# Modulation matmuls alternated over four column strips of the TensorE array

### What does this kernel compute?

```python
mod = jax.nn.silu(c) @ w_ada + b_ada
sh1, sc1, g1, sh2, sc2, g2 = jnp.split(mod[:, None, :], 6, axis=-1)
hn = rmsnorm(x, ln1_g) * (1.0 + sc1) + sh1
z = hn @ w_in
... # four head groups: gated linear attention, RG-LRU, stick-breaking attention, short convolution
x = x + g1 * mix
h2 = rmsnorm(x, ln2_g) * (1.0 + sc2) + sh2
x = x + g2 * (jnp.square(jax.nn.relu(h2 @ mlp_w1)) @ mlp_w2)
```

### What does the change do?

A `w_ada` unit now holds one k tile (128 rows) of four column groups of 256 columns. Eight units (the eight k tiles) make one of six groups m of 1024 columns. The four matmuls of a unit write to four different strips, from partitions 0, 32, 64 and 96 on, each accumulating over the eight units. The read-out comes once for four column groups: one ScalarE copy of 128 partitions, two transposes of 128 x 128 instead of eight of 2 x 128, two additions by VectorE. `mod_bank` is set to zero once at the start. The number of units, their size and the steps at which they run stay.

```diff
-    for q in range(8):
-        plan += modulation(q)
+    for q in range(8):
+        plan += pair(q)
+        plan += {3: [("modrow", 0)], 5: [("modt", 0)], 7: [("modrow", 1)]}.get(q, [])
...
-        at(b + 7, *rows(10 + g))
-        at(b + NG, *turned(10 + g))
+        if g in (1, 5):
+            at(b + 7, ("modrow", 2 + g // 4))
+            at(b + NG, ("modt", 2 + g // 4))
...
-    late_parts = {0: rows(16, 17), 1: turned(16, 17) + rows(18, 19), 2: turned(18, 19) + [("modfin", 1)]}
+    late_parts = {0: [("modrow", TAIL_MOD)], 1: [("modt", TAIL_MOD), ("modfin", 1)]}
...
-        def mod_sums(q):
-            at = 2 * P * (q // 4 % 2)
-            return mod_bank[mod_part(q), at:at + 2 * P]
+        def mod_half(m):
+            at = 2 * P * (m % 2)
+            return mod_bank[:, at:at + 2 * P]
...
-                act.activation(mod_rows(q)[rows, :], mod_sums(q), ACT.Copy).then_inc(row_ok, 1)
+                act.activation(mod_rows(m), mod_half(m), ACT.Copy).then_inc(row_ok, 1)
...
+            dve.memset(mod_bank[:, :], 0.0).then_inc(mod_zero, 1)
...
-                w = raw[slot][:, 0:UNIT].rearrange("p (k n) -> p k n", k=4)
-                for i in range(4):
-                    ins = pe.matmul(mod_sums(q), cond[:, 4 * half + i, :], w[:, i, :], start=(half == 0 and i == 0),
-                                    stop=(half == 1 and i == 3))
+                elif k == 0:
+
+                    pe.wait_ge(row_ok, m)
+                w = raw[slot][:, 0:UNIT].rearrange("p (j n) -> p j n", j=MODQ)
+                for j in range(MODQ):
+                    ins = pe.matmul(mod_half(m)[32 * j:32 * j + 2, :], cond[:, k, :], w[:, j, :], start=(k == 0), stop=(k == MOD_UNITS - 1))
...
-                for i in range(2):
-                    ins = pe.transpose(b[:, 2 * i:2 * i + 2], mod_rows(q)[rows, i * P:(i + 1) * P], ident[rows, rows])
+                for i in range(2):
+                    ins = pe.transpose(b[:, i * P:(i + 1) * P], mod_rows(m)[:, i * P:(i + 1) * P], ident)
...
-        w_ada=i["w_ada"][0].reshape(2, 4, P, 24, 2 * P).transpose(3, 0, 2, 1, 4).reshape(48, P, D_MODEL),
+        w_ada=i["w_ada"][0].reshape(KT, P, NMOD, D_MODEL).transpose(2, 0, 1, 3).reshape(NMOD * KT, P, D_MODEL),
```

More of the change, by code:

```diff
@@ L111 @@
 NO = len(OWN_MAIN)
-TAIL_MODS = (16, 20)
+MODQ = 4
+MOD_UNITS = 8
+NMOD = 6
+TAIL_MOD = 4
 NG = len(PRE_MAIN)
@@ L140, in gates @@
         at(slot, ("gate", s, 0), ("gate", s, 1), ("rgtanh", s), ("rgux", s))
[L142 to L147, removed]
     def pair(q):
         return [("mod", 2 * q), ("mod", 2 * q + 1)]
-    def turned(*qs):
-        return [("modt", q) for q in qs]
     def norm(row, slot):
@@ L164, in schedule @@
     for q in range(8):
-        plan += modulation(q)
+        plan += pair(q)
+        plan += {3: [("modrow", 0)], 5: [("modt", 0)], 7: [("modrow", 1)]}.get(q, [])
         plan += squares.get(q, [])
-    plan += [("modt", 7)] + [("split",) + m[0:3] for m in OWN_MAIN[0:2]] + [("modfin", 0)]
+    plan += [("modt", 1)] + [("split",) + m[0:3] for m in OWN_MAIN[0:2]] + [("modfin", 0)]
     for k in range(KT):
@@ L170, in schedule @@
         if k == 3:
-            plan += pair(8) + rows(8)
+            plan += pair(8)
     plan += [("hk", "own", KT)] + pair(9) + [("params",)]
     plan += [("split",) + m[0:3] for m in OWN_MAIN[2:4]]
-    at(2, *rows(9), *turned(8, 9))
     at(5, ("xload", 0))
@@ L252, in schedule @@
     at(end, ("rgexp", "own"), ("rgu", "own"), ("lrT", last))
-    at(end, ("y", last), *pair(TAIL_MODS[0]))
+    at(end, ("y", last), *pair(16))
     at(end + 1, ("rgsqrt", "own"), ("rgscan", "own"), ("bmul",), ("D", last), ("kd", last), ("ofin",))
@@ L260, in schedule @@
         at(slot + 3, ("osp", row), ("osp", row + 1))
-    for i, n in enumerate(range(2 * TAIL_MODS[0] + 2, 2 * TAIL_MODS[1])):
+    for i, n in enumerate(range(MOD_UNITS * TAIL_MOD + 2, MOD_UNITS * (TAIL_MOD + 1))):
         at(end + 1 + i // 2, ("mod", n))
@@ L284, in schedule @@
         plan.append(("hid", f))
-        plan += {1: [("modrow", 20), ("modrow", 21)], 2: [("modt", 20)], 4: [("mod", 44)], 6: modulation(22)[1:], 8: [("mod", 46)], 10: modulation(23)[1:],
-                 12: [("modt", 23), ("modfin", 2)]}.get(f, [])
+        plan += {4: [("mod", 44)], 6: [("mod", 45)], 8: [("mod", 46)], 10: [("mod", 47), ("modrow", 5)], 12: [("modt", 5), ("modfin", 2)]}.get(f, [])
     for d in range(KT):
@@ L434, in build @@
         act_chain, dve_chain, pool_chain, ss_part = sem("act_chain"), sem("dve_chain"), sem("pool_chain"), sem("ss_part")
-        silu_c, c8_ok, lam_a, init_ok, mod_ok, scc_out = (
-            sem("silu_c"), sem("c8_ok"), sem("lam_a"), sem("init_ok"), sem("mod_ok"), sem("scc_out"))
+        mod_zero, silu_c, c8_ok, lam_a, init_ok, mod_ok, scc_out = (
+            sem("mod_zero"), sem("silu_c"), sem("c8_ok"), sem("lam_a"), sem("init_ok"), sem("mod_ok"), sem("scc_out"))
         sq_ok, sum_ok, rms_ok, t_ok, hi_ok, lo_ok = (
@@ L468, in halves_of, with mod_rows @@
             return h_odd if s not in ("own", "smp") and s % 2 else h_even
-        def mod_part(q):
-            return slice(32 * (q % 4), 32 * (q % 4) + 2)
-        def mod_sums(q):
-            at = 2 * P * (q // 4 % 2)
-            return mod_bank[mod_part(q), at:at + 2 * P]
-        def mod_rows(q):
-            return la[:, 0:2 * P] if q < 10 else o[:, ROW_A, 0:2 * P] if q < TAIL_MODS[0] else (
+        def mod_half(m):
+            at = 2 * P * (m % 2)
+            return mod_bank[:, at:at + 2 * P]
+        def mod_rows(m):
+            return la[:, 0:2 * P] if m < 2 else o[:, ROW_A, 0:2 * P] if m < TAIL_MOD else (
                 kv[(PIECE_NO[NPRE - 1] + 1) % 2][:, 2 * N:2 * N + 2 * P])
@@ L749, in csilu, with modrow @@
                 act.activation(cond[:, :, :], cond[:, :, :], ACT.Silu).then_inc(silu_c, 1)
[L751 to L757, removed]
+            def modrow(m):
+                act.wait_ge(mod_done, MOD_UNITS * (m + 1))
+                if m:
+                    act.wait_ge(full, filled(("modt", m - 1)))
+                if m >= TAIL_MOD:
                     act.wait_ge(full, filled(("av", UNITS[-1].n - HEADS)))
-                rows = mod_part(q)
-                act.activation(mod_rows(q)[rows, :], mod_sums(q), ACT.Copy).then_inc(row_ok, 1)
+                act.activation(mod_rows(m), mod_half(m), ACT.Copy).then_inc(row_ok, 1)
             def split(*key):
@@ L1020, in modfin @@
             def modfin(part):
-                read_out(dve, ("modt", MOD_PARTS[part][1] // 2 - 1))
+                read_out(dve, ("modt", MOD_PARTS[part][1] // 8 - 1))
                 if part < 2:
@@ L1030, in modfin, with modt @@
                 dve.wait_ge(mod_ok, part + 1)
-            def modt(q):
-                b = full_bank(("modt", q))
+            def modt(m):
+                b = full_bank(("modt", m))
                 dve.wait_ge(cst_in, 32)
+                sums = b[:, 0:2 * P].rearrange("p (i j r) -> p j i r", i=2, j=MODQ)
+                cols = slice(2 * MODQ * m, 2 * MODQ * (m + 1))
+                bias = prm[:, R_BADA + cols.start:R_BADA + cols.stop].rearrange("p (j i) -> p j i", i=2)
                 for c in range(2):
-                    ins = dve.tensor_tensor(modT[:, c, 2 * q:2 * q + 2], b[:, 0:4].rearrange("p (n c) -> p c n", c=2)[:, c, :],
-                                            prm[:, R_BADA + 2 * q:R_BADA + 2 * q + 2], ALU.add)
+                    ins = dve.tensor_tensor(modT[:, c, cols].rearrange("p (j i) -> p j i", i=2), sums[:, :, :, c], bias, ALU.add)
                 done(ins)
@@ L1292, in residual @@
                     dve.wait_ge(xres_in, 16)
-                    read_out(dve, ("modt", (2 * KT + step[1]) // 2))
+                    read_out(dve, ("modt", 2 * KT // 8))
                 elif step[0] == "prj" and step[1] == 0:
@@ L1365, in mod @@
             def mod(n):
-                (slot, use), (q, half) = RAW_AT["mod", n], divmod(n, 2)
+                (slot, use), (m, k) = RAW_AT["mod", n], divmod(n, MOD_UNITS)
                 pe.wait_ge(raw_in[slot], 16 * use)
@@ L1370, in mod, with modt @@
                     pe.wait_ge(silu_c, 1)
-                elif half == 0 and q >= 4:
-                    pe.wait_ge(row_ok, TAIL_MODS[0] if q in range(*TAIL_MODS) else max(q - 3, TAIL_MODS[1] * (q >= TAIL_MODS[1])))
-                w = raw[slot][:, 0:UNIT].rearrange("p (k n) -> p k n", k=4)
-                for i in range(4):
-                    ins = pe.matmul(mod_sums(q), cond[:, 4 * half + i, :], w[:, i, :], start=(half == 0 and i == 0),
-                                    stop=(half == 1 and i == 3))
+                    pe.wait_ge(mod_zero, 1)
+                elif k == 0:
[3 more added lines that the diff above has]
+                    ins = pe.matmul(mod_half(m)[32 * j:32 * j + 2, :], cond[:, k, :], w[:, j, :], start=(k == 0), stop=(k == MOD_UNITS - 1))
                 ins.then_inc(mod_done, 1)
-            def modt(q):
-                b = free_bank(("modt", q))
```

(7 more changed lines are left out.)

### What did one profiled run look like?

How to read it: one execution, slowest core, us unless ns; L and a number is a source line. 1 busy time by engine, 2 the same in 40 slices (tenths; PEclk the granted TensorE clock), 3 DMA queues, 4 the chain that set the end, 5 groups by cost and what they waited for, 6 DMA issues and landing times.

```text
span 805.9 us, 12977 instructions; the slowest of 8 cores (792.6 to 805.9 us)
## 1 busy us (share of the span) xinstructions
PE 742.0 (92%) x4967; PEld 630.4 (78%) x4967; DVE 472.0 (59%) x1015; ACT 390.1 (48%) x704; POOL 41.8 (5%) x42
## 2 busy tenths in 40 slices
PE   5879999999999999999999998697988999999995
PEld 1328987878797888978888787446867899999995
DVE  0055436868468575766947578754755466645554
ACT  1245644345554555446554545845445366634331
POOL 0200020002020010201002000000000000000000
PEclk9989998999999999999999999889999999999998
DMA  8777722230300303011030300143596656666651
GB/s 261 217 206 217 218 95 95 61 124 0 106 1 1 106 1 105 1 45 61 1 105 1 107 1 1 33 152 99 161 131 193 208 158 181 178 178 182 184 183 74
DMA packets 32312, 89.30 MB, mean 111 GB/s; under 512 B 4251, under 2 KB 12156, under 8 KB 31996
## 3 DMA queue, kind: packets, MB, share of 16 engines
q1 hardware_dynamic: 32252, 88.48, 37.8%
HBM read 86.46 MB, written 2.01 MB: 110 GB/s over the span
## 4 chain that ended last, share of the span: by engine, by line
PE 73%; DVE 13%; DMA 5%; ACT 5%; issue 3%; SPq 1%; DVEq 0%; ACTq 0%
PE bank L1361 17%; PE bank L1362 16%; PE bank L1363 16%; PE mod_bank L1376 8%; PE bank L1506 4%; DMA raw<-w_ada_in 3%; DVE left L1220 3%; PE bank L1538 2%; DVE xcv L1008 2%; DMA late<-w_ada_in 2%; PE bank L1523 2%; PE bank L1492 2%; DVE taken L1226 1%; DVE rest L1224 1%; PE bank L1474 1%
## 5 line engine op out<-in xcount | busy, mean ns | idle before, releaser
L1047 DVE TENSOR_TENSOR wring_l<-raw,wring_h 128x1024 fp32r<-128x1024 f32 x85 | 104.1, 1225 | 99.0 <-ACT wring_h L769 98.2
L769 ACT ACTIVATE wring_h<-raw 128x1024 fp32r<-128x1024 f32 x85 | 90.0, 1059 | 122.6 <-PE bank L1363 115.9
L1361 PE MATMUL bank<-h_h,wring_h 128*128 128x264 f32 (+1 forms) x424 | 126.3, 298 | 3.2 <-DVE wring_l L1047 2.2
L1363 PE MATMUL bank<-h_l,wring_h 128*128 128x264 f32 (+1 forms) x424 | 123.3, 291 | 0.0
L1362 PE MATMUL bank<-h_h,wring_l 128*128 128x264 f32 (+1 forms) x424 | 123.2, 291 | 0.0
L1361 PE MATMUL bank<-wres_h,wring_h 128*128 128x264 f32 (+2 forms) x352 | 104.8, 298 | 0.0
L1362 PE MATMUL bank<-wres_h,wring_l 128*128 128x264 f32 (+2 forms) x352 | 103.3, 294 | 0.0
L1363 PE MATMUL bank<-wres_l,wring_h 128*128 128x264 f32 (+2 forms) x352 | 103.3, 293 | 0.0
L1376 PE MATMUL mod_bank<-raw,cond 128*2 128x256 f32 x352 | 86.5, 405 | 17.9 <-DMA raw<-w_ada_in 17.9
L1361 PEld LDWEIGHTS bank<-h_h,wring_h 128*128 128x128 f32 x424 | 83.1, 196 | 6.6 <-issue 3.2
L1362 PEld LDWEIGHTS bank<-h_h,wring_l 128*128 128x128 f32 x424 | 82.9, 196 | 0.1
(11 more groups left out here) (212 smaller groups left out, 1409.1 us busy)
## 6 DMA issues: line engine op xcount, KB each, us to landing
raw<-w_in SPq DMA_DIRECT2D x64, 512.0 KB, 4.2
raw<-w_ada_in SPq DMA_DIRECT2D x44, 512.0 KB, 5.1
raw<-w_strips_in SPq DMA_DIRECT2D x17, 512.0 KB, 4.5
xin<-x_pre_in SPq DMA_DIRECT2D x7, 1024.0 KB, 8.3
raw<-w_out_in SPq DMA_DIRECT2D x8, 512.0 KB, 4.1
raw<-w_z_in SPq DMA_DIRECT2D x4, 400.0 KB, 5.0
xin<-x_own_in SPq DMA_DIRECT2D x1, 1328.0 KB, 14.9
xin<-x_res_in SPq DMA_DIRECT2D x1, 1056.0 KB, 9.2
```

The costliest lines, as they stand in the source:

```text
L769: act.activation(unit_halves(step)[0], raw[slot][:, 0:n], ACT.Copy).then_inc(w_hi, 1)
L1047: dve.tensor_tensor(lo, raw[slot][:, 0:n], hi.bitcast(F32), ALU.subtract).then_inc(raw_used, 1)
L1361: pe.matmul(out, w[0], x[0], start=first, stop=False)
L1363: return pe.matmul(out, w[0], x[1], start=False, stop=last)
```

### What were the times without the change?

| | before |
|---|---|
| time, median of 3 runs | 814.41 us (814.17 to 815.29) |
| span of the profiled execution, slowest core | 805.9 us |
| spans of the 8 cores | 792.6 to 805.9 us |
| TensorE matmuls busy | 742.0 us (92%) |
| VectorE busy | 472.0 us (59%) |
| ScalarE busy | 390.1 us (48%) |
| share of TensorE in the chain that ended last | 73% |
| modulation matmuls (L1376) in that chain | 8% |
| loads of w_ada in that chain | 3% into raw, 2% into late |

### What happened to the run time?

The edit saved 3.7% of the run time.

The changed kernel takes 776.99 us (median of 4 runs, 773.18 to 779.75) against 814.3 us before (median of 4 runs). The ratio, which compares fast runs alone while the medians are over all runs, is 0.9626, with a 95% interval of 0.9568 to 0.9684, so 0.9626 x 814.3 = 783.8 us by the ratio, 25.7 to 35.2 us less. The ratio is not that of the two medians (0.954); two later measurements of the same kernel gave medians of 780.42 and 780.05 us and ratios of 0.9666 (0.9544 to 0.9787) and 0.9623 (0.9549 to 0.9698). About 30 us is the figure that all three agree on.

The account below looks back on a forecast made before the run. TensorE was taken as the bound where the seven prefix blocks run. Blocks 10 us, tail 4, units 40 to 47 3, opening 3 and read-outs 1 were summed to about 20 us: 794 us, range 782 to 811.

Parts of the forecast that it names:

- The bound in the blocks: Seven prefix blocks: TensorE is the bound, so faster matmuls give 10 us, nearly all on the path.
- The overlap of matmuls: Pairs of w_ada units: only a matmul's second record overlaps the next one's first; a pair falls from 3.54 to about 1.8 us.
- full overlap: All four strips overlap fully: the blocks would give 16 us and the whole about 31, so 783 us.
- The tail: Four pairs after the blocks hold 17 us, would give 8; 4 counted, because VectorE and ScalarE chains lie beside them.
- The opening: Opening stage, loads alternating with single units: a unit that ends earlier frees its slot earlier, worth 3 us.
- a lower clock on a less busy TensorE: Opening stage: a lower clock takes back part of the 3 us there; no size given.
- Units 40 to 47: w_ada units 40 to 47: forecast to give 3 us.
- The read-outs: Modulation read-outs: eighteen fewer, of 0.21 us on TensorE each, against wider ones, give 1 us.
- the opposite case of the prediction: Strips do not overlap; full-width transposes and a read-out waiting for eight units lengthen the opening: 816 us; chance of slower 0.06.

### Why was the prediction right in direction and too careful in size?

**The main cause.** The kernel is about 30 us faster (ratio 0.9626) because matmuls on different column strips of the array run at the same time. With the layout, the loads and the read-outs of the changed kernel, but all matmuls of a group on one strip, it took 805.2 us; with four strips it took 780.05 us in the same measurement, 25 us less. Per pair of units (eight f32 matmuls, 16 records) TensorE needed 3.54 us with one strip, 1.83 with two and 0.97 with four.

**The bound in the blocks: right.** The prediction said that TensorE bounds the seven blocks and that what is saved there reaches the end. In the trace TensorE stays 96 to 97% busy there before and after. Five blocks with a pair each became 17.7 us shorter. Five times (3.54 - 0.97) is 12.9 us; the rest is 1.5 us of read-outs and small changes (five undisturbed blocks took 5 x 47.4 = 237.0 us before, 222.6 after, so 14.4 us in all) and 3.3 us of blocks before that were 1.5 to 1.8 us longer than their neighbours, at a granted clock of 0.97 on average against 1.00 in their neighbours. Over the eight cores such longer blocks were 10 of 40 before, 15 of 40 with the new layout and one strip for all, and 0, 1 and 0 of 40 in the three profiles with four strips. So they came more often where the modulation matmuls took longer, but what brings them on was not tested. The sixth pair lies ahead of these five blocks, in a stage that became 1.6 to 2.6 us shorter.

**The overlap of matmuls: the step that failed.** The prediction assumed that the second record of a matmul, which needs the same strip as the first, holds back everything behind it, so that a pair would fall to 1.8 us only. It fell to 0.97 us. The four strips start 7 ns apart, and the second records follow 215 ns later, although in the program each stands ahead of the next strip's first. When the four matmuls of a unit were put on strips 0, 0, 1, 1, the first record of strip 1 started 13 ns behind the first of strip 0, past three that waited. A matmul that waits for its strip does not hold back one for a free strip. The blocks were forecast at 10 us for six pairs; six times 2.57 is 15.4 us. The prediction had also priced full overlap, at 783 us, which is what the ratio gives (783.8), but did not forecast it; its 794 us were 10 us too high by the ratio and 17 by the medians (776.99 us, below the low end of 782). That 783 and 783.8 lie so close is in part luck: several of the other terms, below, were off, or right for another reason.

The Trainium skill (TensorE: Matmul & The Clock Gate, Measured speedup vs the span model) puts packed tiles at the duration of one matmul and some 4 ns for each further tile. Applied to f32 over four strips, as an estimate, it would have given the full overlap, and the trace agrees in this: four records start within 20 ns, 7 ns apart where the page has 4. The same page, in the section The mechanism, says that MATMULs are strict FIFO, without reordering; the records here differ from that, and the measurement decides: with strips in the order 0, 0, 1, 1 a record started ahead of three earlier ones on another strip.

**The tail: the size right, the reason not.** Forecast were 4 us out of 8, because chains of VectorE and ScalarE lie beside it. The two stages from the blocks to the last head norm took 91.2 us before and 86.0 to 86.5 us after, about 5 us less. But the modulation matmuls alone gave 10 us there, more than the 8, and what was lost of them was mostly not lost in waits. The whole of that stretch, before and after, on the cores of the two pages (window, length, then busy us and records of PE, PEld, DVE, ACT and POOL, clock, DMA share, GB/s):

```profile
462.40:553.50 91.10, 76.86 (x440) 57.24 (x439) 61.48 (x142) 53.72 (x97) 0.00 (x0) 0.94 0.19 59
```

```profile
435.00:519.60 84.60, 69.79 (x440) 55.63 (x439) 61.29 (x142) 53.61 (x96) 0.00 (x0) 0.88 0.19 63
```

Of it the modulation line had 16.87 us of TensorE before and 6.51 after, 10.4 us less, yet TensorE as a whole was busy for only 7.1 us less, at a granted clock of 0.88 in place of 0.94, and idle for about as long (14.2 and 14.8 us). Over the eight cores the medians say the same: 9.8 us less of modulation, 3.3 us less of TensorE, a granted clock of 0.83 in place of 0.93. So of what the modulation gave, most of what was lost went into other matmuls that ran at a slower clock, and hardly any into waits; that the forecast came out right is luck.

**The opening: right in kind, too small.** Forecast were 3 us, because units that end earlier free their slots earlier; the first projection began 4.5 to 5.4 us earlier. The windows of all engines tell why it is no more, before and after (columns as above):

```profile
0.00:63.00 63.00, 44.77 (x181) 15.69 (x182) 13.98 (x51) 17.86 (x36) 6.80 (x14) 0.92 0.78 226
```

```profile
0.00:56.00 56.00, 24.13 (x168) 3.76 (x168) 9.84 (x30) 12.93 (x22) 6.80 (x14) 1.00 0.82 252
```

TensorE lost 20.6 us of work and the stage 6.5 us on these two cores: the loads, at 226 and now 252 GB/s, set its length. The prediction also named a lower clock on a less busy TensorE as a loss, without a size. The spacing of the records shows it: before, about three in four f32 records of the opening came 215 ns apart; after, nearly every unit ran at the slow spacing (382 ns to its second records, 1.03 us a unit, against 0.61 us for a unit in the MLP), and on the core of the page the first dozen matmuls of the first projection stood 0.28 us apart in the chain of waits instead of 0.15.

**Units 40 to 47, the eight in and before the MLP: not settled, and mostly less than forecast.** Forecast were 3 us. The two stages that hold them went from 85.6 us to 80.7, 85.1 and 84.2 us in three profiles, 0.5 to 4.9 us, while TensorE's busy time in the last 252 us of the span fell from 234.4 to 224.5 us on the cores of the two pages. What the matmuls gave there became largely waits for the loads, before and after (who waited <- for what: us in total, times, longest us):

```profile
PE mod_bank L1376 <- DMA raw<-w_ada_in: 3.8, 4, 1.4
```

```profile
PE mod_bank L1369 <- DMA raw<-w_ada_in: 15.2, 7, 5.9
```

The longest single one ends a load that lies beside six small state stores with about 1,000 packets under 512 bytes: a 512 KB load issued 1.6 us ahead of them took 11.25 us, where 4.63 us had been enough in the kernel before, which issued it 3.1 us ahead. With the stores moved into the MLP that load took 5.31 us, against 15.30 in the changed kernel measured beside it, but a later one then took 14.84, and the kernel stayed at 781.5 us against 780.4. Behind the wait of 5.9 us the granted clock was 0.52 for 5.2 us.

**The read-outs: not settled.** Forecast 1 us for eighteen fewer of them. With the new layout and read-outs but one strip the kernel was 4.7 us (2.0 to 7.6) faster by the ratio, and an undisturbed block 0.4 us shorter. The stages of that trace add up to 0.6 us less than before, so the size stays open. The full-width transposes, which the opposite case of the prediction blamed for a slower opening, take 0.22 us for two, as the narrow ones did (0.21 us).

### What carries over to other kernels?

Matmuls with few stationary columns (here 2) should be spread over the four strips of 32 output partitions, neighbour by neighbour: the time of a group was that of its busiest strip, in f32 and in both orders tried within a unit (0, 1, 2, 3 and 0, 0, 1, 1). Count such a gain only in stages where TensorE ends last; where weight loads set the length, here the opening and the way into the MLP, most of it turns into waits for those loads. Look at the granted clock of the stages that TensorE now leaves less busy: in the tail, 10 us less of modulation came with other matmuls at a slower clock, and about 5 us were left. An experiment that is to undo such a change has to keep neighbouring units on one strip too, or they overlap across the unit's edge.

### What did the runs show of the hardware?

- A matmul record started ahead of three earlier ones that waited for another strip, 13 ns behind the first of them all. With one strip for each unit, the second unit's first record started when exactly three of the first unit's were left waiting, at 861 ns. Both fit a reach of three waiting records; what limits it was not tested.
- An f32 matmul of 128 x 2 against 128 x 256 costs two records of 215 ns in its strip at a granted clock of 1.00. Eight of them on four strips, four records in each strip, kept TensorE for 0.97 us; on one strip it was 3.54 us.
- In the opening stage the rows of most cores give a granted clock of 1.00, and yet the second records of a unit started 382 ns behind the first, and a unit took 1.03 us. That is what the unit right in front of the MLP took, where the rows give 0.50 (1.2 GHz), and not the 0.61 us of a single unit in the MLP. So the granted clock of the rows did not tell the speed of these units, which came one or two at a time between idle stretches of 0.2 to 6.6 us.
- Six stores of 1 to 128 KB made a 512 KB load beside them last 11.25 and 15.30 us; it took 5.31 us when they were moved away, and 4.63 us when it had been issued 3.1 us ahead of them instead of 1.6.
